# Two RMS norms of a decoder step: the root's factor moved behind the products, and the order of conversions around a layer's second norm

### Which function is being tuned?

```python
def _rmsnorm(x, g):
    y = x * lax.rsqrt(jnp.mean(x * x, axis=-1, keepdims=True) + EPS)
    return y * g
def _swiglu(h, wg, wu, wd):
    return (jax.nn.silu(h @ wg) * (h @ wu)) @ wd
def _moe(h, rw, rb, wg, wu, wd):
    top_v, top_i = lax.top_k(h @ rw + rb, TOP_K)
    probs = jax.nn.softmax(top_v, axis=-1)
    comb = jnp.sum(jax.nn.one_hot(top_i, N_EXPERTS) * probs[..., None], axis=-2)
    for e in range(N_EXPERTS):
        out = out + comb[..., e:e + 1] * _swiglu(h, wg[e], wu[e], wd[e])
    return out
def _trunk(x, ...):
    for l in range(DEPTH):
        x = x + _mixer(_rmsnorm(x, norm_mix_g[l]), ...)          # ends with: @ w_out
        hn = _rmsnorm(x, norm_ffn_g[l])                          # the second norm
        x = x + (_swiglu(hn, ...) if l % 2 == 0 else _moe(hn, ...))
    return _rmsnorm(x, final_norm_g)
```

### Which lines change?

Both second norms are deferred. `hn_hi` and `hn_lo` are now made from `x` times gain, tile by tile while the output projection still runs, and the factor `rs` is applied later: in the dense layer to the gate product before Silu and to the down product's result; in layer 1 to the logits, to the gate before Silu (`slot_r`, gathered for each slot) and in the slots' weights (`slot_w`). DVE adds the squares over the tiles, so that PE sums them in one product (layer 0, `sum_bank`, placed ahead of chunk 2), or in three of one column (layer 1). The first two dense chunks use the mixer's ring (`unit_ring`) and the first three are converted ahead of the root. In layer 1 the logits are turned after the first token tile, `disp` is built ahead of `comb_lo` and chunk 1's low part. In an item, `PS` and `S` stand ahead of the second product, the first Silu waits for the slot factor, and DVE's `tokens_low` and `hidden_low(3)` stand ahead of chunk 10's low part. The first down product of a dense half waits tile by tile.

```diff
--- before.py
+++ after.py
...
+        sum_bank = bank[6][:, 0:T]
+
+        def unit_ring(u, g):
+
+            if isinstance(u, int) and u == 0 and g < 2:
+                i = (plan.split[("unit", 0)] + g) % SPLIT
+                return w_hi[i], w_lo[i]
+            return uw_hi[g % SPLIT], uw_lo[g % SPLIT]
...
+                for k in range(KD):
+                    split(l, WO + 2 + k)
+                    if l == 0 and k >= KD - 2:
+                        unit_high(0, k - (KD - 2))
+                    act.wait_ge(x_ready, 16 * l + k + 1)
+                    act.activation(squares[1][:, k], x[:, k], ACT.Square).then_inc(sq_ready, 1)
+                    act.activation(hn_hi[:, k], x[:, k], ACT.Identity, scale=sm("g_ffn", l, k)).then_inc(hnh_ready, 1)
                 if l == 0:
-                    norm(("norm2", l), 2 * l + 1, lambda: (unit_high(0, 0), unit_high(0, 1)), lambda k: split(0, WO + 2 + k))
...
-                    high(0, 0)
...
-                    act.activation(lg[:, :, :].rearrange("p b e -> p (b e)"), evac(("logits",), P, 3 * NEXP), ACT.Copy)\
-                        .then_inc(a_free, 1)
+                    act.wait_ge(sum_full, 2)
+                    act.activation(rs_t[:, :], sum_bank[:, 0:3], ACT.Sqrt, bias=eps[:, :], scale=1.0 / D).then_inc(root_ready, 1)
                     for i in range(12):
                         h, b = i // 6, i % 3
+                        if i == 1:
+                            act.activation(lg[:, :, :].rearrange("p b e -> p (b e)"), evac(("logits",), P, 3 * NEXP), ACT.Copy)\
+                                .then_inc(a_free, 1)
+                        if i == 3:
+                            high(0, 0)
                         act.activation((tok_hi, tok_lo)[i % 6 // 3][:, b, 512 * h:512 * h + 512], evac(("tok", i), P, 512),
                                        ACT.Copy).then_inc(a_free, 1)
                         if i == 5:
                             act.wait_ge(diff_ready, 1)
                             act.activation(rm[:, 4, :], rm[:, 3, :], ACT.Exp).then_inc(ediff_ready, 1)
+                    act.wait_ge(comb_ready, 1)
+                    act.activation(comb_hi[:, :, :], comb[:, :, :], ACT.Copy).then_inc(comb_hi_ready, 1)
                     high(0, 1)
-                    act.wait_ge(comb_ready, 1)
...
-                        usplit(g + 2)
+                        if g or u:
+                            usplit(g + 2)
...
-                            act.wait_ge(a_full, ab + f + 1 + UNIT_A * u)
+                            act.wait_ge(a_free, ab + f + 1 + UNIT_A * u)
...
-                            act.activation(silu[:, f % 3], a_bank[f % 3][:, 0:T], ACT.Silu).then_inc(a_free, 1)
+                            act.activation(silu[:, f % 3], th[:, f % 2], ACT.Silu).then_inc(ffn_silu, 1)
...
+                        if b == 0:
+                            act.wait_ge(small_free, small_no(r, u, "PS", last)[0] + 1)
                         act.wait_ge(v_full, wide(it, 2 * b))
-                        act.activation(hid[:, BLK * b:BLK * b + BLK], wide_bank[2 * b % 4][:, 0:BLK], ACT.Silu)\
+                        act.activation(hid[:, BLK * b:BLK * b + BLK], wide_bank[2 * b % 4][:, 0:BLK], ACT.Silu, scale=slot_r[:, 0:1])\
...
-                        if c in (1, 3, 5, 7):
+                        if c in (3, 5, 7):
                             silu_(c // 2)
+                        if c == 2:
+                            silu_(0)
...
+                def scaled_low(k):
+                    dve.wait_ge(hnh_ready, 16 * l + 8 + k + 1)
+                    dve.scalar_tensor_tensor(hn_lo[:, k], x[:, k], sm("g_ffn", l, k), hn_hi[:, k].bitcast(F32), ALU.mult,
+                                             ALU.subtract).then_inc(hn_ready, 1)
+
+                def summed(k):
+                    dve.wait_ge(sq_ready, 16 * l + 8 + k + 1)
+                    if k:
+                        chain(dve.tensor_tensor(squares[1][:, 0], squares[1][:, 0], squares[1][:, k], ALU.add))
+
...
-                norm(("norm2", l), 2 * l + 1, lambda k: sm("g_ffn", l, k), None if l else lambda: unit_low(0, 0))
+                    if m:
+                        scaled_low(m - 1)
+                        summed(m - 1)
+                    if l == 0 and m == KD - 2:
+                        unit_low(0, 0)
                 if l == 0:
+                    scaled_low(KD - 1)
                     unit_low(0, 1)
+                    summed(KD - 1)
+                    dve.sem_inc(sum_ready, 1)
+                    dve.sem_inc(xn_ready, KD)
+                    unit_low(0, 2)
+                    dve.wait_ge(root_ready, 1)
+                    chain(dve.reciprocal(rs[:, :], rs[:, :]))
                 if l == 1:
+                    scaled_low(KD - 1)
+                    summed(KD - 1)
+                    dve.sem_inc(sum_ready, 1)
+                    dve.sem_inc(xn_ready, KD)
+                    dve.wait_ge(root_ready, 2)
+                    chain(dve.reciprocal(rs_t[:, :], rs_t[:, :]))
+                    for c in range(2):
+                        chain(dve.tensor_copy(comb[:, :, NEXP + c], rs_t[:, :]))
...
+                    full = [P, 3, SLOTS]
+                    dve.tensor_tensor(disp[:, :, :], slot_no[:, :].unsqueeze(1).to_broadcast(full),
+                                      rt[:, 5, :, 0:1].to_broadcast(full), ALU.is_equal).then_inc(disp_ready, 1)
                     dve.wait_ge(comb_hi_ready, 1)
+                    chain(dve.tensor_tensor(comb_lo[:, :, :], comb[:, :, :], comb_hi[:, :, :].bitcast(F32), ALU.subtract))
                     low(0, 1)
-                    chain(dve.tensor_tensor(comb_lo[:, :, :], k1, comb_hi[:, :, :].bitcast(F32), ALU.subtract))
...
-                            dve.tensor_tensor(x[:, m], v_bank[q % 2][:, 0:T], x[:, m], ALU.add).then_inc(v_free, 1)
+                            dve.tensor_tensor(tmp[:, :], v_bank[q % 2][:, 0:T], rs[:, :], ALU.mult).then_inc(v_free, 1)
                             dve.wait_ge(v_free, vb + q + 1 + UNIT_V * u)
-                for m in range(KD):
-                    dve.sem_inc(x_ready, 1)
+                            if u < N_UNITS - 1:
+                                chain(dve.tensor_tensor(x[:, m], tmp[:, :], x[:, m], ALU.add))
+                            else:
+                                dve.tensor_tensor(x[:, m], tmp[:, :], x[:, m], ALU.add).then_inc(x_ready, 1)
+                                dve.wait_ge(x_ready, KD + m + 1)
...
-                        if c in (2, 4, 6, 8):
+                        if c in (4, 6, 8):
                             product(c // 2 - 1)
                         if c == 2:
                             no, src = small("PS")
+                            dve.tensor_copy(slot_r[:, 0:1], src[:, NEXP:NEXP + 1]).then_inc(slot_ready, 1)
+                            dve.wait_ge(slot_ready, it + 1)
                             w = src[:, u:u + 1] if last else src[:, bass.ds(u, 1)]
-                            dve.tensor_copy(slot_w[:, 0:1], w).then_inc(small_free, 1)
+                            dve.tensor_tensor(slot_w[:, 0:1], w, slot_r[:, 0:1], ALU.mult).then_inc(small_free, 1)
                             dve.wait_ge(small_free, no + 1)
+                            product(0)
...
+                        if c == 8:
+                            if not last:
+                                tokens_low(*small_no(r, u, "G0"), r, 2 + 2 * u, 0)
+                            hidden_low(3)
-                        if c == 8:
-                            if not last:
-                                tokens_low(*small_no(r, u, "G0"), r, 2 + 2 * u, 0)
-                            hidden_low(3)
...
-                norm(("norm2", l), 2 * l + 1)
...
+                    pe.wait_ge(sum_ready, 2)
                     for b, t0 in enumerate(TOKS):
+                        mm = pe.matmul(sum_bank[:, b:b + 1], squares[1][:, 0, t0:t0 + P], ones[:, 0:1], start=True, stop=True)
+                    mm.then_inc(sum_full, 1)
...
+                        if i == 1:
+                            logits()
...
+                        w_h, w_l = unit_ring(u, g)
+                        if u == 0 and g == 2:
+                            pe.wait_ge(sum_ready, 1)
+                            pe.matmul(sum_bank, ones[:, :], squares[1][:, 0], start=True, stop=True).then_inc(sum_full, 1)
...
-                        if g == 2 * FT:
-                            pe.wait_ge(hid_lo_ready, hb + FT + FT * u)
                         product3(v_bank[q % 2][:, 0:T], cols(w_h, FT), cols(w_l, FT), [hid_hi[:, k] for k in range(FT)],
-                                 [hid_lo[:, k] for k in range(FT)], v_full)
+                                 [hid_lo[:, k] for k in range(FT)], v_full,
+                                 ready=None if q > FT else lambda k: pe.wait_ge(hid_lo_ready, hb + k + 1 + FT * u))
...
                     for b in range(4):
                         projected(2 * b)
```

(5 more changed lines are left out.)

61 lines of the change are left out of this document (38 added, 23 removed).

### What did one profiled run look like?

The page is one execution under the profiler, slowest core; times in us unless marked ns, Lnnn a source line. Parts: engine busy times, 40 slices in busy tenths (PEclk is TensorE's granted clock), DMA queues, the critical chain, the costliest instruction groups (busy, mean ns, idle before and its releaser), DMA issues.

```text
span 1523.5 us, 23176 instructions
## 1 busy us (share of the span) xinstructions
PE 1365.5 (90%) x9186; PEld 1324.1 (87%) x9186; DVE 968.9 (64%) x1256; ACT 688.8 (45%) x787; POOL 64.0 (4%) x117
## 2 busy tenths in 40 slices
PE   5784799999799999898869999879999999999996
PEld 4773799999799999888769989779999999999995
DVE  6898921365544444389871345446788788888884
ACT  4354221344443333345521234346666666666662
POOL 2001300100000000000210200000000000000000
PEclk9896887999899999999988899959999999999998
DMA  5332652445445456132482435526787787887860
GB/s 205 100 97 57 106 158 68 124 146 176 152 152 167 124 152 207 50 107 92 96 146 99 126 101 159 207 76 219 278 304 293 275 335 265 303 309 260 316 253 36
DMA packets 47456, 262.64 MB, mean 172 GB/s; under 512 B 6048, under 2 KB 6624, under 8 KB 34832
## 3 DMA queue, kind: packets, MB, share of 16 engines
q1 hardware_dynamic: 42048, 243.55, 46.3%
q0 software_dynamic: 4752, 15.37, 5.6%
q10 hardware_dynamic: 576, 2.62, 0.4%
HBM read 255.89 MB, written 5.62 MB: 172 GB/s over the span
## 4 chain that ended last, share of the span: by engine, by line
PE 74%; DVE 15%; ACT 4%; issue 4%; DMA 3%; DVEq 0%; ACTq 0%; SPq 0%
PE bank L1757 21%; PE bank L1759 20%; PE bank L1758 20%; DMA raw<-w_in_in 3%; DVE w_lo L1046 2%; PE s_bank L1990 2%; PE bank L1769 2%; ACT mw_hi L754 1%; PE s_bank L1872 1%; PE bank L1872 1%; PE bank L1748 1%; DVE rs L1067 1%; ACT w_hi L747 1%; PE bank L1955 1%; DVE squares L1078 1%
## 5 line engine op out<-in xcount | busy, mean ns | idle before, releaser
L1052 DVE TENSOR_TENSOR mw_lo<-mraw,mw_hi 128x2816 fp32r<-128x2816 f32 x96 | 296.7, 3090 | 73.3 <-ACT mw_hi L754 64.9
L1757 PE MATMUL bank<-hn_hi,w_hi 128*128 128x320 f32 x640 | 218.9, 342 | 55.7 <-DVE w_lo L1046 42.9
L754 ACT ACTIVATE mw_hi<-mraw 128x2816 fp32r<-128x2816 f32 x96 | 245.0, 2552 | 7.5 <-PE bank L1759 7.4
L1046 DVE TENSOR_TENSOR w_lo<-raw,w_hi 128x1024 fp32r<-128x1024 f32 x128 | 154.5, 1224 | 114.4 <-ACT w_hi L747 111.4
L1758 PE MATMUL bank<-hn_lo,w_hi 128*128 128x320 f32 x640 | 211.8, 331 | 0.0
L1759 PE MATMUL bank<-hn_hi,w_lo 128*128 128x320 f32 x640 | 211.3, 330 | 0.0
L1757 PEld LDWEIGHTS bank<-hn_hi,w_hi 128*128 128x128 f32 x640 | 133.8, 209 | 63.7 <-DVE w_lo L1046 47.5
L1757 PE MATMUL bank<-mw_hi,x_hi 128*128 128x352 f32 x512 | 168.6, 329 | 1.9 <-DVE x_lo L1623 1.9
L1759 PE MATMUL bank<-mw_hi,x_lo 128*128 128x352 f32 x512 | 165.7, 324 | 0.0
L1758 PE MATMUL bank<-mw_lo,x_hi 128*128 128x352 f32 x512 | 165.1, 322 | 0.0
L747 ACT ACTIVATE w_hi<-raw 128x1024 fp32r<-128x1024 f32 x128 | 132.8, 1051 | 70.1 <-PE bank L1759 47.7
(11 more groups left out here) (418 smaller groups left out, 2836.0 us busy)
## 6 DMA issues: line engine op xcount, KB each, us to landing
mraw<-w_moe_in SPq DMA_DIRECT2D x96, 1408.0 KB, 7.6
raw<-w_in_in SPq DMA_DIRECT2D x88, 512.0 KB, 4.1
...
```

The costliest lines, as they stand in the source:

```text
L754: act.activation(mw_hi[c % MSPLIT][:, :], mraw[slot][:, :], ACT.Copy).then_inc(hi_ready, 1)
L1046: dve.tensor_tensor(w_lo[g % SPLIT][:, :], raw[slot][:, :], w_hi[g % SPLIT][:, :].bitcast(F32), ALU.subtract).then_inc(lo_ready, 1)
L1052: dve.tensor_tensor(mw_lo[c % MSPLIT][:, :], mraw[c % MRAW][:, :], mw_hi[c % MSPLIT][:, :].bitcast(F32), ALU.subtract).then_inc(lo_ready, 1)
L1757: pe.matmul(out, w_h[k], x_h[k], start=start and k == 0, stop=False)
```

### How fast was the old version?

| | |
|---|---|
| median of 3 runs | 1528.73 us (1524.1 to 1531.37) |
| the profiled execution: its time | 1525.27 us |
| its span in the trace | 1523.5 us |
| busy: PE, PEld, DVE, ACT | 90%, 87%, 64%, 45% of the span |
| granted TensorE clock, mean | 0.932 of full speed |

### What was predicted before the run?

PE is busy 90% of the span, so only idle stretches or lower clock can shorten it. 10.2 + 3.6 + 19.8 + 8.7 = 42.3 us off gives 1483.0 (1486.4 by the median): forecast 1485, range 1471 to 1500.

### Did it help?

Run time went down by 2.9%.

The changed kernel takes **1483.38 us** (median of 4 runs, 1477.94 to 1484.31), the kernel before 1526.41 in the same comparison (1523.19 to 1531.37): ratio 0.9708, interval 0.9670 to 0.9746, 43.0 us less. The forecast was 1485, from a sum of 42.3 us less.

A forecast was written before the change was run, and what follows sets the result against it.

The forecast's parts named there:

- Layer 0's norm: Sum, root, reciprocal and scaling ahead of the first dense product go: 11.9 us less a clock charge of 1.7, net 10.2.
- the stall: New PE wait of 2.65 us at dense chunk 3, whose conversion stands behind the first Silu.
- The splits ahead: Per projection product, ACT needs 2.0 us and DVE 2.7, both below 3.52, so no stall was taken.
- Dense down products: The first down product needs only its first low tile, so the wait for all eleven goes: 3.6 us gained.
- Layer 1: From the projection to the first expert: deferred norm, early `disp`, gather left at half clock; 19.8 us gained.
- Items: Waits on `ht_lo` go in seven items, 1.24 us each: 8.7 us gained; the last item's wait of 2.47 stays.
- The chain of the first Silu: Work added before chunk 4 in each item; costs nothing while its cover, 0.3 us before PE asks for chunk 4, holds.
- Rival C: Chunk 4 is late in every item: 1 us short loses 8 us over 8 items, 1493 us; chance 0.21.
- The end: The part behind the last item, for which the forecast sum had no term: taken as unchanged, 0 us.
- Rival B: Clock is up through layer 1's router and gather: 8.6 us less, 1476 us; chance 0.14.
- D: Norm changes fail: long stall at chunk 3 or late `disp`, half of 30 us lost, 1500 us; chance 0.06.
- E: Slower: a further pair of conversions, 5.6 us, on each item's first Silu chain, about 1540 us; chance 0.04.

The follow-up runs named there:

- Experiment 3: Changed kernel with the dense layer's chunk 3 converted ahead of the root on both engines; 1482.99 us, ratio 0.9695.
- experiment 9: Changed kernel with two useless 128x320 copies on DVE ahead of the slot factor in every item; the items' stretch took 461.04 us.
- experiments 10: Changed kernel without the code of further rounds; from last scatter product to final sum 2.42 us, where the changed kernel takes 6.21.
- 11: Kernel before without the code of further rounds; from last scatter product to final sum 2.41 us, where the kernel before takes 4.02.
- experiments 1: Changed kernel with chunk 10's low part put back ahead of the next tokens and block 3's low part in step 8 of an item; 1495.37 us.
- experiments 7: Changed kernel with twelve extra 320-column matmuls ahead of the places, where PE waits for the selection; 1483.93 us, ratio 0.9696.
- 8: Changed kernel with twelve extra 320-column matmuls ahead of the places and eight behind them; 3.6 us gained in its stretches.

### Why was the prediction right, point by point?

- **Layer 0's norm: 10.2 forecast, 10.1 measured.** Chunk 3 was ready 394.05 - 380.10 = 13.95 us after the projection (13.76 forecast), the stall 2.52 (2.65), and the clock took 399.22 - 394.05 - 3.52 = 1.65 (1.7). Experiment 3 shows that stall and half clock hang together there, and experiment 9 that the half clock can stay away: seven of the eight traces with the stall pay the 1.7. The splits ahead fitted, with no wait.
- **Dense down products: 3.6 forecast, about 4.0 measured** (12.1 - 10.1 = 2.0 at the first, the same in the distance between products at the second). The profile's 1.8 counts from a modelled end of the matmul ahead; what a sequence loses is the distance of starts.
- **Layer 1: 19.8 forecast, 20.3 measured.** Right: the gather begins straight behind the last token tile, `disp` early, the gather at half clock. Wrong inside: I had tiles 1 to 5 at half clock and the selection hidden behind them. They ran at full clock (1.00 from 963.5 to 967.6), were done early, and PE waited 1.65 for the selection. The start of the places, 969.33 - 959.39 = 9.94 us after the projection (10.6 forecast), was set by the selection. The first expert's product comes 1032.49 - 992.07 = 40.4 us earlier, 34.5 without the first row's 5.9 (34 forecast).
- **Items: 8.7 forecast, 10.0 measured**, for the same reason as the down products: 1.22 of wait is 1.74 - 0.36 = 1.38 between starts (1131.39 to 1133.13 us in the kernel before, against 0.36 between its neighbours). The chain of the first Silu cost nothing: cover 0.3 forecast, 0.25 in the trace, 0.20 by experiment 9. Rival C did not come.
- **The end: 0 forecast, 3.1 lost.** The one step that failed is that I took the part behind the last item as unchanged. 2.2 of it is the jump (experiments 10 and 11), all between DVE's branch and its next instruction; 0.9 lies behind it, in the final sum's matmuls, 6.95 us instead of 6.07 at the lower clock. Why DVE's jump is longer in the changed kernel stays open: moving or adding instructions in the skipped code (experiments 1 and 9) left the stretch at 6.2 to 6.4, and so did experiment 3, whose edit lies outside it.
- **Sum:** 10.1 + 4.0 + 20.3 + 10.0 - 3.1 = 41.3, forecast 42.3, medians 43.0. The profile's 47.3 holds 5.9 us of the first row besides. So two errors of some 2 to 3 us, with opposite signs, met: the gains were sized too small by 2.1 in all, and the end was forgotten. That the sum came out within 1 us is luck, the signs and places of its terms are not.
- **Rival B** fell: gather and clock are as in the kernel before. Its reason, that no stall means no half clock, was tried in experiments 7 and 8 and fell with them. D and E did not come either: PE waits for `disp` no more, and the stall at chunk 3 is 2.52 us.
